# A constant tile of 80 columns becomes 32 columns wide

**Profile.** The page is one execution under the profiler, slowest core; times in us unless marked ns, Lnnn a source line. Parts: engine busy times, 40 slices in busy tenths (PEclk is TensorE's granted clock), DMA queues, the critical chain, the costliest instruction groups (busy, mean ns, idle before and its releaser), DMA issues.

```text
span 2230.8 us, 31758 instructions
## 1 busy us (share of the span) xinstructions
PE 2202.5 (99%) x10262; PEld 1805.0 (81%) x10262; DVE 953.6 (43%) x1716; ACT 523.9 (23%) x1013; POOL 1323.4 (59%) x884
## 2 busy tenths in 40 slices
PE   9999999999999999999999999999999999999996
PEld 7888888877788888888888888888778888888885
DVE  5331344578755433023433223536877453321334
ACT  3110112543553210001111101125345432100111
POOL 7666657544446665665766666584444376657653
PEclk9999999999999999999999999999999999999998
DMA  5343223222113222332333332232212132223222
GB/s 185 97 136 108 94 81 123 91 66 70 62 53 106 97 95 85 103 104 77 104 105 122 111 108 94 79 128 81 66 62 67 48 115 97 99 81 108 98 79 77
DMA packets 68219, 209.88 MB, mean 94 GB/s; under 512 B 7536, under 2 KB 10776, under 8 KB 67864
## 3 DMA queue, kind: packets, MB, share of 16 engines
q1 hardware_dynamic: 64128, 203.62, 28.1%
q10 hardware_dynamic: 3992, 5.00, 0.7%
HBM read 206.48 MB, written 3.68 MB: 94 GB/s over the span
## 4 chain that ended last, share of the span: by engine, by line
PE 94%; DVE 4%; ACT 1%; issue 1%; DMA 0%; DVEq 0%; ACTq 0%
PE bank L606 29%; PE bank L608 29%; PE bank L607 29%; PE obank L859 1%; PE sbank L804 1%; PE tbank L826 1%; DVE picks L1356 1%; DVE top L1354 1%; PE obank L617 0%; PE sbank L796 0%; PE sbank L779 0%; DMA h<-in_xT 0%; PE obank L843 0%; PE sbank L757 0%; PE sbank L810 0%
## 5 line engine op out<-in xcount | busy, mean ns | idle before, releaser
L541 POOL TENSOR_TENSOR wL<-raw,wH 128x1024 fp32r<-128x1024 f32 (+3 forms) x424 | 893.4, 2107 | 35.4
L538 POOL TENSOR_SCALAR wH<-raw 128x1024 fp32r<-128x1024 f32 (+3 forms) x424 | 397.8, 938 | 830.1 <-PE bank L608 807.3
L606 PE MATMUL bank<-u0H,wH 128*128 128x512 f32 x1376 | 537.4, 391 | 0.0
L608 PE MATMUL bank<-u0L,wH 128*128 128x512 f32 x1376 | 535.4, 389 | 0.0
L607 PE MATMUL bank<-u0H,wL 128*128 128x512 f32 x1376 | 535.3, 389 | 0.0
L607 PEld LDWEIGHTS bank<-u0H,wL 128*128 128x128 f32 x1376 | 258.3, 188 | 54.4 <-issue 1.0
L606 PEld LDWEIGHTS bank<-u0H,wH 128*128 128x128 f32 x1376 | 258.3, 188 | 54.3 <-issue 1.0
L608 PEld LDWEIGHTS bank<-u0L,wH 128*128 128x128 f32 x1376 | 258.2, 188 | 54.0
L606 PE MATMUL bank<-u1H,wH 128*128 128x512 f32 x704 | 292.9, 416 | 0.0
L608 PE MATMUL bank<-u1L,wH 128*128 128x512 f32 x704 | 275.1, 391 | 0.0
L607 PE MATMUL bank<-u1H,wL 128*128 128x512 f32 x704 | 274.8, 390 | 0.0
(11 more groups left out here) (189 smaller groups left out, 2178.3 us busy)
## 6 DMA issues: line engine op xcount, KB each, us to landing
raw<-in_wA SPq DMA_DIRECT2D x176, 512.0 KB, 3.3
raw<-in_wM SPq DMA_DIRECT2D x96, 512.0 KB, 3.3
raw<-in_wB SPq DMA_DIRECT2D x64, 384.0 KB, 3.0
raw<-in_wB SPq DMA_DIRECT2D x64, 320.0 KB, 2.9
raw<-in_wR SPq DMA_DIRECT2D x32, 256.0 KB, 2.6
mem<-in_memT SPq DMA_DIRECT2D x2, 1024.0 KB, 6.5
near_bias<-bias_rows ACTq DMA_DIRECT2D x2, 1024.0 KB, 6.3
outT<-gate_a SPq DMA_DIRECT2D x4, 512.0 KB, 2.7
```

What stands on the lines that cost most here:

```text
L538: pool.tensor_scalar(wH[:, w, 0:cols], raw[:, slot, 0:cols], 1.0, 0.0, ALU.mult, ALU.add).then_inc(rounded, 1)
L541: pool.tensor_tensor(wL[:, w, 0:cols], raw[:, slot, 0:cols], wH[:, w, 0:cols].bitcast(F32), ALU.subtract).then_inc(split_done, 1)
L606: pe.matmul(dst, a, hi[:, k, :], start=first and i == 0, stop=False)
L608: mm = pe.matmul(dst, a, lo[:, k, :], start=False, stop=last and i == len(tiles) - 1)
```

**Old kernel.**

- median of 3 runs: 2232.35 us (2231.76 to 2232.58)
- the profiled execution's own time: 2232.58 us
- its span in the profile: 2230.8 us
- TensorE matmuls (PE): 2202.5 us busy, 99% of the span, 10,262 instructions
- TensorE weight loads (PEld): 1805.0 us, 81%
- VectorE (DVE): 953.6 us, 43%
- ScalarE (ACT): 523.9 us, 23%
- GpSimd (POOL): 1323.4 us, 59%

**Computes.**

```python
def swiglu(x, w_in, w_out):
    a, b = jnp.split(x @ w_in, 2, axis=-1)
    return (jax.nn.silu(a) * b) @ w_out

def rmsnorm(x, g):
    xf = x.astype(jnp.float32)
    y = xf * lax.rsqrt(jnp.mean(xf * xf, axis=-1, keepdims=True) + EPS)
    return (y * g.astype(jnp.float32)).astype(x.dtype)

for l in range(DEPTH):
    h = h + 0.5 * swiglu(rmsnorm(h, ffn1_norm[l]), ffn1_w_in[l], ffn1_w_out[l])
    u = rmsnorm(h, mix_norm[l])
    q_a, c_kv, iq, ik, iw, z_pool, q_c, gate_pre = jnp.split(u @ w_in[l], split_pts, axis=-1)
    ...
    h = h + merged @ w_out[l]
    h = h + 0.5 * swiglu(rmsnorm(h, ffn2_norm[l]), ffn2_w_in[l], ffn2_w_out[l])
return rmsnorm(h, final_norm)
```

**Patch.** The tile `eps` gets `LINE // 4` = 32 columns of 4 bytes instead of 80. It takes 128 bytes per partition instead of 320, so all tiles declared behind it begin 192 bytes earlier. Its fill writes 32 columns instead of 80.

```diff
         over_d = sb("over_d", [P, P])
         over_r = sb("over_r", [P, P])
-        eps = sb("eps", [P, 80])
+        eps = sb("eps", [P, LINE // 4])
         sg = sb("sg", [P, 2, T])
         iw = sb("iw", [P, QB, IH])
```

**Estimate beforehand.** The prediction took TensorE, busy for 99% of the span, as the bound. From 2232 us it took off nothing for an unchanged matmul pace and named 2233 us with the spread of the runs, range 2228 to 2290.

**After the run.** The kernel now needs 0.79% more time.

The changed kernel takes 2250.21 us (median of 6 runs, 2246.08 to 2253.94) against 2232.17 us (6 runs, 2231.76 to 2233.36): a ratio of 1.0079, with a 95% interval of 1.0065 to 1.0093. It is slower by 18 us. The profiled execution took 2246.63 us, with a span of 2244.8 us, 14.0 us longer than before.

A forecast was written before the change was run, and what follows sets the result against it.

The forecast's parts named there:

- That only the place of tiles changes: Whole kernel: one starting VectorE memset shortens, worth at most 0.125 us; otherwise only tiles behind `eps` begin 192 bytes earlier.
- Which matmuls could be touched: TensorE products reading the moved `u0`, `hid` and `y` tiles: 6,624 matmuls of 512 columns; `u1H` and weights stay.
- No change in the pace as the likeliest: Matmuls on moved tiles read at the same pace: 2232 us less nothing, 2233 with run spread; chance of same 0.5.
- The small price on the other side: Matmuls on moved tiles: one or two ns more each, adding 7 to 13 us; chance of slower overall 0.4.
- A row read in two pieces: Moved 2,048-byte rows: about 15 ns fixed cost paid twice 6,624 times, adding 99 us, about 2331; slower overall 0.4.
- No tile whose place costs time now: Products with `u0H` and `hidH`, at 391 and 389 ns: no row slow because of its place; chance of faster 0.1.

**Why the kernel became slower, and where the prediction stood.**

**The cause.** The change removes 192 bytes ahead of the tiles that TensorE reads as moving rows (the activations that a weight tile is multiplied by) in most of its large products, and so displaces them against the weight tiles, which stayed. TensorE, 99% busy, then needs 686.7 ns instead of 680.0 for the three matmuls of a weight tile. Summed over the trace, the products with `u0` and `hid` tiles account for 13.8 of the 14.0 us by which the span of the profiled execution grew. That the distance between moving rows and weights decides, and not the place of either, is shown by two kernels: with every tile moved by 64 bytes together the time stayed at 2232.96 us (ratio 1.0000), and with the weight tiles moved by 64 bytes while the activations that they are multiplied by kept their places it rose to 2279.93 us (ratio 1.0212).

**That only the place of tiles changes: right.** The shorter fill took 85 ns instead of 125, at 1.5 us from the start. With the small tiles moved and the fill shortened, but the large tiles put back, the kernel took 2233.19 us, as before.

**Which matmuls could be touched: right in the main.** The prediction named 6,624 matmuls of 512 columns that read `u0`, `hid` and `y` tiles, and said that `u1H` and the weights stay. In the profile after, the products with `u1H` and `u1L` keep their 416, 390 and 391 ns, and the `u0L` and `hidL` ones take 394 where they took 389. The count left out 96 more with `u0` tiles (lines 627, 628 and 631) and those of 256 columns with `y` tiles.

**No change in the pace as the likeliest: wrong.** This is the step that failed. The prediction found no row with a price for a tile's place and took that for none. But in the kernel before all these rows lie whole multiples of 512 bytes away from the weight tiles, so no two rows of its trace could be compared for one: the trace of before is silent on it, which is no evidence for zero. The runs show a price of 2.2 ns for each matmul with the moved rows. The named time was 2233 us, and the time measured was 2250.21 us; it lies inside the range of 2228 to 2290 only because that left room for a price that the prediction held less likely.

**The small price on the other side: nearly right in size.** One or two ns for each matmul were put at 7 to 13 us; it was 6.7 / 3 = 2.2 ns on average, 14.0 us in the profiled execution and 18 us between the medians. The prediction had no reason for this size, so that it came near is luck.

**A row read in two pieces: wrong as a mechanism.** As the strongest way to a slower kernel the prediction named a moved row that is read in two pieces and pays a fixed cost of about 15 ns twice. Its 99 us were not seen in any kernel. Moreover, in the kernel before the rows already begin 128 bytes past a multiple of 2,048 and cross that border; with the moved tiles 128 bytes lower they begin exactly on it, and that kernel took 2271.10 us (ratio 1.0170).

**No tile whose place costs time now: wrong for a small group.** On this ground the prediction put the chance of a faster kernel low. In the changed kernel the 96 matmuls of 256 columns that multiply `wH` and `wL` by the moved `yH` and `yL` start 113.3 ns apart, where it was 120.0: the same displacement that slows the matmuls of 512 columns makes these faster, by some 0.6 us in all. With the weights moved by 64 bytes they take about 113.4 ns too, and with a displacement of 256 bytes 120 again.

**Other engines are not the cause.** In the changed kernel the intervals behind products with `hidH` and `hidL` average 228.8 ns where GpSimd is busy all through (some 1,200 of them) and 228.6 where it is idle (some 530); for the kernel with moved weights the two are 233.3 and 233.3. VectorE and ScalarE make as little difference (at most 0.2 ns in these two kernels). With the low parts of the weights alone moved by 64 bytes, the three intervals of a tile became 229.2, 235.8 and 228.3 ns: the loss keeps to a place in TensorE's own order. The clock is not the cause either: the granted clock was 0.997 of 2.4 GHz in both profiled executions. What is left is TensorE's own two streams from SBUF, the moving rows and the weight loads; this is concluded from what the runs rule out, and no run shows the two meet. The weight loads themselves still take 188 ns each, so the loss shows in the starts of the matmuls alone.

The Trainium skill, on the page "SBUF — State Buffer", section "Who interferes with whom", gives TensorE two read ports, one for the moving operand and one for weight loads, and calls them independent. In these runs the pace of the matmuls hangs on how the two lie to each other: moving only the weights by 64 bytes made the three matmuls of a weight tile 20.0 ns longer, and the measurement decides. The same section says that TensorE (PE) never waits on anyone. As far as other engines go the trace agrees, with 228.8 against 228.6 ns beside a busy and an idle GpSimd.

**What stays open.** The sums of three intervals of 512 columns grew by 6.7 ns (moving rows displaced by 192 bytes), 13.3 (low weights alone by 64) and 20.0 (all weights by 64), one, two and three times 6.67 ns, which is 16 cycles at the granted full clock of 2.4 GHz; with 128 bytes the mean was 17.2 ns, with more spread. The three intervals of 256 columns fell from 360 to 340 ns, by three times 6.67. A wait for a turn of fixed length would look like this, but that was not tested. Nor is it settled which read waits for which, why 256 columns gain where 512 lose, whether the price returns between 256 and 512 bytes, or why the runs of the changed kernel spread over 8 us where those of the kernel before spread over 2. The profiled execution was one of the fastest of them, so the 4 us between its 14.0 and the 18 of the medians are explained by no trace.

**What to carry to other kernels.**

Where TensorE is the limit and each matmul has its own weight load, the distance in SBUF between the moving rows and the weights can be part of the kernel's speed: here 192 and 128 bytes off the pattern cost 0.8 and 1.7%, 64 bytes cost 2.1% (there the products with `u1` tiles were off it too), and 256 bytes cost nothing. So a small tile declared ahead of large ones is best padded so that its neighbours keep their distances, or change them by 256 bytes. The pattern of this kernel is not the best for every product, as those of 256 columns show, so after any change of a tile's size the pace is read from start to start of steady matmuls, which shows 2 ns in 227 that no wait and no idle time names. Where a trace has only one layout, its silence on the price of another is no forecast.

**What the runs showed of the hardware.**

A place within 128 or 2,048 bytes did not matter by itself: 64 bytes off for all tiles gave 2232.96 us, and rows that begin exactly on a multiple of 2,048, with the weights left where they were, gave 2271.10 us. The displacement between the two tiles that TensorE reads did: with rows that lie 0, 64, 128, 192 and 256 bytes lower against the weights, each matmul of 512 columns in the products with `hid` tiles took 226.7, 233.3, 232.4, 228.9 and 226.7 ns from start to start. Matmuls of 256 columns took 120.0 ns at 0 and at 256 bytes, and 113.3 at 192.
